# Expert weights of a mixture-of-experts layer fetched as whole 2 MB matrices instead of 1 MB halves

**Profile.** One profiled execution on the slowest core, in us unless ns is written; L12 is line 12 of the kernel. 1 busy time (PEld: TensorE's weight loads), 2 busy tenths in 40 slices (PEclk: granted clock), 3 DMA queues, 4 the chain that ended last, 5 costly groups with the idle time before them and its releaser, 6 DMA issues. The chain is left out here.

```text
span 1767.1 us, 19591 instructions
## 1 busy us (share of the span) xinstructions
PE 1583.7 (90%) x7628; PEld 886.7 (50%) x7628; DVE 758.1 (43%) x1426; ACT 414.7 (23%) x770; POOL 44.5 (3%) x48
## 2 busy tenths in 40 slices
PE   3989999759999999999858999996599999999994
PEld 2768888553333333333246797876333333333331
DVE  3364335332434343434445634462244444444434
ACT  3523434211111111111235244342011111111112
POOL 1000000000000000000000000000000000000000
PEclk9979999859999999999989899997599999999998
DMA  6211111199999999999541121014999999999992
GB/s 214 90 36 50 58 48 48 25 411 386 421 420 421 420 421 420 421 421 421 211 156 50 37 72 50 34 48 178 383 422 421 421 420 421 421 421 420 421 421 111
DMA packets 89958, 472.33 MB, mean 267 GB/s; under 512 B 12288, under 2 KB 25088, under 8 KB 40576
## 3 DMA queue, kind: packets, MB, share of 16 engines
q1 hardware_dynamic: 85248, 454.19, 63.4%
q0 software_dynamic: 4608, 16.78, 2.4%
HBM read 464.65 MB, written 6.29 MB: 266 GB/s over the span
## 5 line engine op out<-in xcount | busy, mean ns | idle before, releaser
L1323 PE MATMUL pz<-e_raw,xs 128*64 128x512 f32 x2048 | 494.2, 605 | 7.4 <-DMA e_raw<-in_expert_w_up 4.6
L1475 DVE TENSOR_TENSOR x<-x,side 128x512 f32<-128x512 f32 x256 | 175.3, 687 | 217.3 <-PE side L1357 216.4
L1323 PEld LDWEIGHTS pz<-e_raw,xs 128*64 128x64 f32 x2048 | 131.7, 137 | 247.5 <-issue 239.7
L1338 PE MATMUL pz<-e_raw,hs 128*64 128x512 f32 x1024 | 248.6, 608 | 6.2 <-DVE hs L1462 6.2
L792 DVE TENSOR_TENSOR w_lo<-raw,w_hi 128x384 fp32r<-128x384 f32 (+1 forms) x160 | 95.4, 610 | 185.6 <-ACT w_hi L641 185.3
L437 PE MATMUL pz<-w_hi,a_hi 128*128 128x384 f32 (+1 forms) x448 | 166.4, 371 | 4.2 <-ACT arena L688 2.2
L1425 ACT ACTIVATE act_g<-pz 64x512 f32<-64x512 f32 x64 | 37.7, 589 | 564.1 <-PE pz L1323 564.1
L1491 DVE SCALAR_TENSOR_TENSOR y_lo<-pz,weight_of,y_hi 64x512 fp32r<-64x512 f32 x128 | 96.0, 750 | 161.1 <-ACT y_hi L1433 159.0
L437 PE MATMUL pz<-w_hi,a_lo 128*128 128x384 f32 (+1 forms) x448 | 161.2, 360 | 0.0
L437 PE MATMUL pz<-w_lo,a_hi 128*128 128x384 f32 (+1 forms) x448 | 161.1, 360 | 0.0
L1433 ACT ACTIVATE y_hi<-pz,weight_of 64x512 fp32r<-64x512 f32 x128 | 87.3, 682 | 293.7 <-PE pz L1338 292.1
(11 more groups left out here) (222 smaller groups left out, 1476.2 us busy)
## 6 DMA issues: line engine op xcount, KB each, us to landing
e_raw<-in_expert_w_gate SPq DMA_DIRECT2D x128, 1024.0 KB, 25.2
e_raw<-in_expert_w_up SPq DMA_DIRECT2D x128, 1024.0 KB, 26.2
e_raw<-in_expert_w_down SPq DMA_DIRECT2D x128, 1024.0 KB, 26.8
raw<-in_w_in SPq DMA_DIRECT2D x12, 1536.0 KB, 6.7
raw<-in_w_in SPq DMA_DIRECT2D x4, 2048.0 KB, 12.6
raw<-in_w_out SPq DMA_DIRECT2D x4, 2048.0 KB, 8.5
h_rows<-h SPq DMA_DIRECT2D x8, 512.0 KB, 12.5
x<-in_x SPq DMA_DIRECT2D x1, 2048.0 KB, 7.8
```

Source lines behind the costliest of these rows:

```text
L1323: last = pe.matmul(gu[e_par][CAP * w:CAP * w + CAP, :], xs[:, kt, CAP * e_par:CAP * e_par + CAP], source[w][:, 512 * k:512 * k + 512], sta ...
L1338: last = pe.matmul(yp[CAP * c:CAP * c + CAP, :], hs[:, f, :], source[:, D * k + 512 * c:D * k + 512 * c + 512], start=(f == 0), stop=(f == ...
L1475: dve.tensor_tensor(to, to, sums[i % 2][:], ALU.add).then_inc(sem["combined"], 1)
```

**Starting point.**

- median of 3 runs: 1774.91 us (1766.26 to 1777.61)
- profiled execution, its own time: 1768.94 us
- its span: 1767.1 us
- TensorE busy: 1583.7 us (90%)
- VectorE, ScalarE busy: 758.1 us, 414.7 us
- mean granted TensorE clock: 0.945
- HBM read: 464.65 MB
- packets under 8 KB / in all: 40576 / 89958
- issues from each of gate, up, down: 128, of 1024 KB each
- issue to landing, median: gate, up, down: 25.2, 26.2, 26.8 us

**Computes.**

```python
def hier_moe(h, w_group, w_expert, w_gate, w_up, w_down):
    ...            # top-1 group of 4, then top-2 of its 8 experts, with softmax gates
    def expert_block(args):
        xb, e = args
        hb = jax.nn.silu(xb @ w_gate[e]) * (xb @ w_up[e])    # 1024 -> 512
        return hb @ w_down[e]                                # 512 -> 1024
    ...

for l in range(DEPTH):          # DEPTH = 2
    ...                         # mixers and output projection
    h = rmsnorm(x, norm_ffn[l])
    x = x + hier_moe(h, router_group[l], router_expert[l], expert_w_gate[l],
                     expert_w_up[l], expert_w_down[l])
```

**Change tried.** The ring has 9 places of 2 MB, the fetched piece is a whole matrix, and a place is refilled when both halves of its matrix have been used. The matmuls, their order and the bytes are those of before; each half of the arithmetic reads its half of the place.

```diff
@@ router_block
-            for n in range(4):
+            for n in range(2):
                 load_piece(sp, l, T, args, sem, n)
             for t in range(TT):
                 sp.wait_ge(sem["xn_ready"], t + 1)
                 sp.dma_start(T["h_dram"][P * t:P * t + P, :], h[:, t, :]).then_inc(sem["h_stored"], 16)
-            for n in range(4, SLOTS - SPARE):
+            for n in range(2, SLOTS - SPARE):
                 load_piece(sp, l, T, args, sem, n)
@@
-HALF_W = 2048
-SLOTS = 18
-SPARE = 2
+WIDE = 4096
+SLOTS = 9
+SPARE = 1
@@
-PIECES = [(e, w, half) for e, kind, half in UNITS_OF for w in ((0, 1) if kind == "up" else (2,))]
+PIECES = [(e, w) for e, kind, half in UNITS_OF if half for w in ((0, 1) if kind == "up" else (2,))]
@@ unit_of
-    e, w, half = PIECES[n]
-    return UNIT_AT[(e, "up" if w < 2 else "down", half)]
+    e, w = PIECES[n]
+    return UNIT_AT[(e, "up" if w < 2 else "down", 1)]
@@ load_piece
-    e, w, half = PIECES[n]
-    sp.dma_start(T["e_raw"][:, n % SLOTS, :], expert_weights(args)[w][l, e][:, HALF_W * half:HALF_W * (half + 1)]
+    e, w = PIECES[n]
+    sp.dma_start(T["e_raw"][:, n % SLOTS, :], expert_weights(args)[w][l, e]
                  ).then_inc(sem[f"w{n % SLOTS}"], 16)
@@ gate_up_half
-                source = [landed(PIECE_AT[(e, w, half)]) for w in range(2)]
+                source = [landed(PIECE_AT[(e, w)])[:, 2048 * half:2048 * half + 2048] for w in range(2)]
@@ down_half
-                source = landed(PIECE_AT[(e, 2, half)])
+                source = landed(PIECE_AT[(e, 2)])[:, 2048 * half:2048 * half + 2048]
```

More of the change, by code:

```diff
@@ L1642, in trunk @@
             restart()
-            with nc.sbuf_tensor("e_raw", [P, SLOTS, HALF_W], F32) as T["e_raw"]:
+            with nc.sbuf_tensor("e_raw", [P, SLOTS, WIDE], F32) as T["e_raw"]:
                 router_block(nc, l, T, args, cst, sem)
```

**Effect.** The edit cost 0.6% of the run time.

The changed kernel takes 1787.14 us (median of 12 runs, 1777.88 to 1798.44) against 1774.12 us for the kernel before on the same chips (12 runs, 1765.67 to 1784.69). The ratio is 1.006, 95% interval 1.0036 to 1.0083: a small slowdown, clear of the noise. The profiled execution took 1779.33 us, its span is 1777.5 us.

A forecast was written before the change was run, and what follows sets the result against it. It took TensorE and DMA as both limiting the expert stage; 2 x 8.3 = 16.6 us on 1774.9 gives 1791.5, less some 3 us for longer packets, so 1788 us, 8 times in 10 between 1771 and 1799.

The forecast's parts named there:

- What bounds the stage: Expert stage: TensorE and DMA (421 GB/s) both at their limits, ring just empty at the end, last expert waited for 0.18 us.
- Refills start 3.3 us later: Start of the expert stage: first places come free at 411.07 instead of 407.80, so DMA stands idle 3.3 us longer.
- Gate and up have to be in as wholes, 5.0 us later: Last expert: both halves must land before the first matmul; the second halves, 2 MB more, take 5.0 us.
- The delay is one wait of 8.3 us at the last expert: Stage's tail: last expert starts 8.3 us later, everything behind it moves along; earlier experts add nothing.
- Doubling the packets to 16 KB: Weight transfers: packets go from 8 to 16 KB; rate allowed to rise a third of a per cent, some 3 us in all.
- the prediction's opposite case: Weight transfers: fixed packet cost lifts rate by 2%, data come 9.6 us earlier per layer, no tail waits; 1771 us.
- ring delay: Expert stages of both layers: later refill and waiting for wholes, 2 x 8.3 = 16.6 us.
- the gain from packets: Weight transfers: time won back by 16 KB packets, put at some 3 us in all.

**Why the prediction was near in its total and wrong in two of its terms.**

The main cause of the slowdown is the coarser ring in a stage where weights arrive no faster than they are used. With whole matrices in ring and waits, but 8 KB rows as before, the stretch from the first to the last silu of a layer took 458.3 us against 449.7: 8.6 us a layer. Against it stand 6.3 us a layer that the faster transfer gives back (452.0 us with 16 KB rows), and 2.8 us more are lost ahead of the stretch, where the first gather of tokens comes late. Net (8.6 - 6.3 + 2.8) x 2 = 10 us; measured were 13.0 us between the medians, and 10.6 us by the ratio of 1.006 (6.4 to 14.7 us by its interval).

- *What bounds the stage: TensorE and DMA both, the ring just empty at the end.* Held in the main. In mid-stage TensorE was busy 50.00 of 50 us and the DMA engines had no pause, and a delay of 3.3 us put on the transfers alone came out in full at the end of the layer. But the ring was empty sooner than the prediction read it: before the change TensorE already waited 0.55 and 1.48 us at experts 27 and 29 (counted from 0) and 0.18 us at 31, the last; the prediction had only the last of these.
- *Refills start 3.3 us later.* Held. With only the moment of the refill changed in the kernel before, so that a place waits for both halves of its matrix to be used, the stretch grew by 3.3 us a layer and the kernel by a ratio of 1.0042 (1.0005 to 1.0079).
- *Gate and up have to be in as wholes, 5.0 us later.* Held in size: with only this wait changed in the kernel before, the stretch grew by 4.9 us a layer (ratio 1.0053, 1.0024 to 1.0082).
- *The delay is one wait of 8.3 us at the last expert; earlier ones are waited for by less and add nothing.* Wrong as a picture. TensorE waited about 1 us at each of experts 23, 25, 27 and 29, and not at the last, beside which no gather runs (the layer's last one is issued at 802 us). The sum was saved because a stage that lives on its transfers ends when they allow it, however the waits are dealt out: between 727 and 819 us of the span each pair of experts took 30.7 us, the time of its bytes, and not the 29.4 us that TensorE needs.
- *Doubling the packets to 16 KB raises the rate by a third of a per cent, 3 us in all.* This is the term that was mis-sized. The rate went from 421 to 427 GB/s, 1.4%; putting the 8 KB rows back into the changed kernel cost 6.3 us a layer, 12.6 us in all. In the trace's records a packet of 8 KB takes 312 ns in the median and one of 16 KB 613 ns, 11 ns less than two of the short ones. That reads as a small fixed cost of each packet; as an estimate 96 matrices x 8 x 11 ns = 8.4 us a layer, in size near the 6.3 us measured and not equal to it. The Trainium skill, "DMA: Bandwidth & Descriptors", section "Where 436 GB/s comes from", puts the fabric's ceiling at 435 GB/s. By that figure an estimate of some 3% more rate at most was to be had over the 421 GB/s of before, more than the 2% of the prediction's opposite case, in which no wait is left. Both measured rates agree with the ceiling in that they stay below it.
- *The first gather was left out of the sum altogether.* TensorE waits for it with nothing else to do, 9.3 us before and 11.8 after; from the router's first transpose to the first silu it is 57.3 us before and 60.1 after. With only the packets in flight at that moment put back to 8 KB rows, it is 57.1 us. The gather is 9 packets on each DMA engine. If each of them waits for one packet of the weights, the longer ones cost 9 x (613 - 312) ns = 2.7 us, for the 2.5 measured. The Trainium skill, "DMA: Bandwidth & Descriptors", section "Queues, rings and completion order", states that an engine goes round its queues and drains a whole packet before it switches; the trace agrees, by the 2.5 us above.

So 16.6 us of ring delay was right in size (17.2 measured), the gain from packets was put 9.6 us too small, and a loss of 5.6 us was missing. The last two errors have opposite signs and partly cancel: 17.2 - 12.6 + 5.6 = 10.2 us where the prediction had 13.6. From the median before of 1774.1 us the measured terms lead to 1784.3; the other 2.8 us up to 1787.1 are in no term, and lie within the interval of the ratio. That 1788 us came so close is in part luck.

What stays open: behind the last expert the kernel after is 1.1 us a layer longer in its profile, where TensorE's mean granted clock from 860 to 880 us is 0.86 (before 0.91) and the first add-back matmuls take 0.63 us instead of 0.40. The kernels of the experiments had 21.3 to 24.6 us there. The changed kernel with 8 KB rows had 23.9 us in both layers, just as with 16 KB rows, while the two layers of one kernel differed by up to 2.6 us. I count it as scatter, without having shown it.

**What to carry to other kernels.**

Where a ring of buffers is drained by the end of a stage, price a coarser piece twice, once for the later refill at the start and once for the later usable moment at the end, and set the gain in transfer rate over all the bytes against it: here 3.3 + 4.9 us a layer against 6.3. The faster rate can only buy back time in which the arithmetic waits for data. Before the change that was 4.6 us in all, so the 12.6 us of gain were there only because the coarser ring had made more to win back; 16 KB rows in a ring as fine as before were not run. Look at what else shares the DMA engines: a small transfer with nothing to hide behind came 2.5 us later here beside long packets, so the packets in flight around it can be kept short while the rest of the stream is long.

**What the runs showed of the hardware.**

- A 16 KB row shows as one packet and 16 KB rows beat 8 KB rows by 1.4% in rate (427 against 421 GB/s), though the engines already read as fully busy with the short ones. A busy share of 1.01 does not say that the rate is at its end.
- Code that the change does not touch scattered more than the change is worth: the six profiles reach layer 0's router between 348.4 and 361.5 us. The 12 runs of the changed kernel follow the mean granted clock, from a span of 1776.0 us at 0.942 to 1796.7 us at 0.927. The stretch from first to last silu, at full clock almost throughout, repeated within 0.3 us between the layers of every kernel, and is what could tell 3 us from 5.
